# Projecting the first four tiles of a hybrid decoder layer as one batch of 512 tokens

## What was changed

The first NB = 4 tiles are no longer done one by one. Their transposes go into four banks, each holding two blocks of 128 features for all 512 tokens, and the projections then run on 512 tokens, by weight: gz, v, q and k, r, H, C, B. The attention and states of tiles 0 to 3 still follow one another, between the projections. The convolution of the four tiles is done on 512 columns. From tile 4 on the old step runs; the output projections of tiles 0 to 4 are made in steps 5 and 6. x of the first five tiles is loaded in the queue of the weights, ahead of them or between them; the w_in parts are ordered vg, qk, r, H, C, B. The vectors of w_ada are stored in another order, and their last six chunks, and the MLP weights loaded early, are issued at other steps. The sample tile is tile 9 instead of 6, and the 16 updates of its states are no longer in one run but spread between the other work of the step. Two more places for x lie in the space of the second stage's h2T.

The core of the diff:

```diff
+NB = 4
-SPOS = 6
+SPOS = 9
...
+VECS = (1, 0, 2, 4, 3, 5)
+MOD_AT = {6: 6, 7: 7, 8: 9, 9: 8, 10: 10, 12: 11}
...
+def late_outs(k):
+    return {5: (0, 1, None), 6: (2, 3, 4)}.get(k, (k - 2 if k > 6 else None, None, None))

 def pe_order():
-    for j in range(4):
+    yield "bT", 0
+    yield "bT", 1
+    yield "mod", 0
+    yield "bT", 2
+    yield "bT", 3
+    for j in (1, 2, 3):
         yield "mod", j
-    yield "T", 0
-    for k in range(NT):
+    yield "bgz", 0
+    yield "v", 0
+    yield "bgu", 0
+    yield "bgu", 1
+    for j in (1, 2, 3):
+        yield "v", j
+    for m in range(4):
+        yield "bqk", m
+    yield "r", 0
+    yield "r", 1
+    yield "att", 0
+    yield "r", 2
+    yield "r", 3
+    yield "bH", 0
+    yield "o", 0
+    yield "kv", 0
+    for c in (1, 2, 3):
+        yield "bH", c
+    yield "att", 1
+    yield "oT", 0
+    yield "T", 4
+    yield "bC", 0
+    yield "o", 1
+    yield "kv", 1
+    for c in (1, 2, 3):
+        yield "bC", c
+    yield "att", 2
+    yield "oT", 1
+    for k in range(NB, NT):
+        head, mid, end = late_outs(k)
         yield "gz", k
         yield "H", k
-        if k >= 2:
-            yield "out", k - 2
-        if k >= 1:
+        if head is not None:
+            yield "out", head
+        if k > NB:
             yield "att", k - 1
-        yield "C", k
+            yield "C", k
         yield "gu", k
         yield "v", k
-        if k == 1:
+        if k == NB:
+            yield "o", 2
+            yield "kv", 2
             yield "mod", 4
-        if k >= 1:
-            yield "o", k - 1
+            yield "bB", 0
+            yield "bB", 1
+            yield "mod", 5
+            yield "bB", 2
+            yield "att", 3
+            yield "oT", 2
+            yield "bB", 3
+            yield "sel", (4, 0)
+            yield "sel", (4, 1)
+            yield "C", k
+        yield "o", k - 1
+        if k == SPOS + 1:
+            yield "kvs", 0
+            yield "kvs", 1
+        else:
             yield "kv", k - 1
-        if k == 1:
-            yield "mod", 5
-            yield "sel", (4, 0)
+        if mid is not None:
+            yield "out", mid
+        if k == NB:
+            yield "sel", (5, 0)
+            yield "sel", (5, 1)
...
         yield "r", k
+        if k == SPOS + 1:
+            yield "kvs", 2
+            yield "kvs", 3
...
+                elif what == "bT":
+                    pe.wait_ge(in_cst, CONSTS_IN)
+                    pe.wait_ge(xn_ready, i + 1)
+                    for kc in range(8):
+                        c0 = (kc % 2) * 512 + i * 128
+                        t = pe.transpose(out=pbb[4 + kc // 2][:, c0:c0 + 128], in_=xn[i % 2][:, kc * 128:(kc + 1) * 128], identity=ident_b)
...
+                elif what == "bgz":
+                    b = take((what, i))
+                    pe.wait_ge(in_vg, 16)
+                    for q in range(4):
+                        emptied(("bT", q))
+                    group(b, pb[b][0:16, :], lambda kc: w_vg[:, kc, 512:528], lambda kc: hTb[:, kc, :], 8)
...
         def pool_order():
+            for n, j in ((0, None), (1, 0), (2, None), (3, 1), (None, 2)):
+                if n is not None:
+                    yield "x", n
+                if j is not None:
+                    yield "ada", j
             yield "clear", 0
-            for j in range(3):
-                yield "ada", j
-            yield "clear_qm", 0
             yield "w_in", 0
...
                 elif what == "w_in":
                     load_ada(3)
                     pool.dma_start(out=wmix[:, 0:4224], in_=w_vgd).then_inc(in_vg, 16)
+                    pool.dma_start(out=xr[NB], in_=xp[NB * 128:(NB + 1) * 128, :]).then_inc(in_xfirst[NB], 16)
+                    pool.dma_start(out=mix_chunk[4], in_=w_qkd).then_inc(in_qk, 16)
+                    pool.dma_start(out=mix_chunk[2], in_=w_rd).then_inc(in_r, 16)
                     pool.dma_start(out=mix_chunk[0], in_=w_Hd).then_inc(in_H, 16)
                     pool.dma_start(out=mix_chunk[1], in_=w_Cd).then_inc(in_C, 16)
-                    pool.dma_start(out=mix_chunk[2], in_=w_rd).then_inc(in_r, 16)
                     pool.dma_start(out=mix_chunk[3], in_=w_Bd).then_inc(in_B, 16)
-                    pool.dma_start(out=mix_chunk[4], in_=w_qkd).then_inc(in_qk, 16)
```

More of the change, by code:

```diff
@@ L26 @@
 NU = NBLK * NE
-VEC_SLOT = {0: 1, 1: 0, 3: 3, 4: 2}
+VECS = (1, 0, 2, 4, 3, 5)
+VEC_SLOT = {0: 0, 1: 1, 3: 2, 4: 3}
+ADA_SLOT = (0, 1, 2, 0, 1, 2, 1, 2, 0, 1, 2, 0)
+ADA_USE = [ADA_SLOT[:j + 1].count(ADA_SLOT[j]) for j in range(12)]
+MOD_AT = {6: 6, 7: 7, 8: 9, 9: 8, 10: 10, 12: 11}
 def V(apobj, dims):
@@ L179, in bank_uses @@
     for what, i in pe_order():
-        if what == "T":
+        if what in ("bgz", "bgu", "bqk", "bH", "bC", "bB") or (what in ("v", "r") and i < NB) or (what == "mod" and i in (4, 5)) \
+                or (what == "sel" and i[0] < 10):
+            use((what, i), FIRST[ring_first[0] % 5])
+            ring_first[0] += 1
+        elif what == "mod" and i < 4:
+            use(("mod", i), (0, 2, 3, 0)[i])
+        elif what == "bT":
+            if i == NB - 1:
+                for q in range(4):
+                    use(("bT", q), 4 + q)
+        elif what == "T":
             bank = 7 if i != NT else 2
@@ L185, in bank_uses @@
         elif what == "sel":
-            use(("sel", i), 0 if i[0] < 10 else next_up())
+            use(("sel", i), next_up())
         elif what == "out":
@@ L192, in bank_uses @@
             use(("att", i), 4)
-        elif what == "kv" and i == SPOS:
-            for m in range(8):
-                use(("kvs", m), (5, 1)[m % 2])
+        elif what == "kvs":
+            use((what, i), (5, 1)[i % 2])
         elif what == "up":
@@ L287, in build_program @@
         fg_row = fgv[:, :]
-        xr = [sb(f"xr{i}", [128, D]) for i in range(NX)]
+        xr5 = [sb(f"xr{i}", [128, D]) for i in range(NX)]
         xn = [sb(f"xn{i}", [128, D], BF16) for i in range(2)]
@@ L315, in build_program @@
         rl = [er[:, :], u_p[:, :, :].rearrange("p c t -> p (c t)")[:, 0:512]]
+        xr = [t[:, :] for t in xr5] + [h2x[:, i, :] for i in range(2)]
+        hTb = h2b.rearrange("p (k t) -> p k t", k=8)
+        f3, f4, f5 = [pre_chunk[i].bitcast(F32) for i in (3, 4, 5)]
+        z_b4, u_b4 = [a.rearrange("p (c t) -> p c t", c=4) for a in (f3, f4)]
+        elb, cumb, ekb = f3[:, 0:1024], f3[:, 1024:2048], f4[:, 0:1024]
+        mixTb = pre_chunk[0].rearrange("p (c t) -> p c t", c=8)
+        eqb = late[:, 0:1024]
+        v_b4 = late[:, 1024:2048].bitcast(BF16)
+        qinb = [tmpG[:, 512 * i:512 * (i + 1)].bitcast(BF16).rearrange("p (c t) -> p c t", c=2) for i in range(2)]
+        kinb = G[1][:, 0:512].bitcast(BF16).rearrange("p (c t) -> p c t", c=2)
+        gzb = er[0:16, :]
         ss = sb("ss", [128, 6])
@@ L338, in build_program @@
         in_dn = [sem(f"in_dn{e}") for e in range(NE)]
-        in_x = [sem(f"in_x{i}") for i in range(NX)]
-        out_x = [sem(f"out_x{i}") for i in range(NX)]
+        in_x = [sem(f"in_x{i}") for i in range(NX + 2)]
+        in_xfirst = [sem(f"in_xfirst{i}") for i in range(NB + 1)]
+        out_x = [sem(f"out_x{i}") for i in range(NX + 2)]
         in_sg, in_fg = sem("in_sg"), sem("in_fg")
@@ L375, in h_dst, with v_of, sr_of, er_of @@
             return h2T[(j // 2) % 2][:, kc, (j % 2) * 128:(j % 2 + 1) * 128]
+        def v_of(i):
+            return v_b4[:, 512 * i:512 * (i + 1)] if i < NB else v_bf[i % 2]
+        def sr_of(i):
+            return f5[:, 512 * i:512 * (i + 1)] if i < NB else sr[i % 2]
+        def er_of(i):
+            return flat(hin) if i < NB and i % 2 else er[:, :]
+        def mix_of(i, kc):
+            return mixTb[:, kc, part(i)] if i < NB else mixT[i % 2][:, kc, :]
+        def qin_of(i, hh):
+            return qinb[hh][:, :, part(i)] if i < NB else qinz[hh]
+        def kin_of(i):
+            return kinb[:, :, part(i)] if i < NB else kin
+        def eq_last(i, c):
+            t = 512 * c + 128 * i + 127
+            return eqb[:, t:t + 1] if i < NB else eq[i % 2][:, c, 127:128]
+        def gates(i):
+            return 1 if i < NB else i - NB + 2
+        def qins(i):
+            return 2 * (i - NB + 1)
+        def conv_no(i):
+            return i - NB + 1
+        U_SHIFTS = LAST - NB + 1
         RELU = {}
@@ L427, in tensor_program @@
                     pe.matmul(pb[b][:, :], lhsT=esel, rhs=modc[j % 2][:, :], start=True, stop=True).then_inc(full[b], 1)
+                elif what == "bT":
+                    pe.wait_ge(in_cst, CONSTS_IN)
[3 more added lines that the diff above has]
+                        t = pe.transpose(out=pbb[4 + kc // 2][:, c0:c0 + 128], in_=xn[i % 2][:, kc * 128:(kc + 1) * 128], identity=ident_b)
+                        if i == NB - 1 and kc % 2:
+                            t.then_inc(full[4 + kc // 2], 1)
+                    if i < NB - 1:
+                        t.then_inc(xn_read, 1)
                 elif what == "T":
```

(168 more changed lines are left out.)

458 lines of the change are left out of this document (307 added, 151 removed).

## The computation

```python
def layer(x, c, gla_state, conv_state, ...):
    mod = (silu(c) @ w_ada + b_ada)[:, None, :]            # D = 1024, six vectors of D
    sh1, sc1, g1, sh2, sc2, g2 = split(mod, 6, axis=-1)
    h = rmsnorm(x, norm1_g) * (1 + sc1) + sh1
    m, gla_new, conv_new = mixer(h, gla_state, conv_state, ...)
    x = x + g1 * m
    h = rmsnorm(x, norm2_g) * (1 + sc2) + sh2
    x = x + g2 * (square(relu(h @ w_up)) @ w_down)         # w_up (1024, 4096)
    return x, gla_new, conv_new

def mixer(h, gla_state, conv_state, ...):
    q, k, v, gz, r, bg, cg, hin = split(h @ w_in, ...)     # 256 256 512 16 512 512 512 512
    logd = log_sigmoid(gz @ w_gate_up + b_gate) / 16
    o, gla_new = gla_recurrence(q, k, v, logd, gla_state)  # S = diag(exp logd) S + k^T v, o = q S; 4 heads
    o = rmsnorm(o, gla_norm_g) * silu(r)
    u = cg * hin                                           # conv over 3 tokens, state carried
    yc = bg * (sum of w_conv[j] * u shifted by j)
    return concat([o, yc]) @ w_out, gla_new, last two rows of u
```

## The kernel as it stood

| what | value |
|---|---|
| time, median of 3 runs | 917.33 us (916.14 to 917.77) |
| the profiled execution: time, span of its slowest core | 916.39 us, 914.9 us |
| spans of the 8 cores | 907.2 to 914.9 us |
| TensorE (PE) busy | 826.0 us, 90% |
| weight loads of TensorE (PEld) | 575.9 us, 63% |
| VectorE (DVE), ScalarE (ACT), GpSimd (POOL) busy | 40%, 33%, 28% |
| the chain that ended last | PE 86%, DMA 6%, issue 2%, DVE 2% |
| HBM read, written | 96.65 MB, 20.12 MB |

### One profiled run, no edit

One profiled execution on the slowest core, in us unless ns is written; L12 is line 12 of the kernel. 1 busy time (PEld: TensorE's weight loads), 2 busy tenths in 40 slices (PEclk: granted clock), 3 DMA queues, 4 the chain that ended last, 5 costly groups with the idle time before them and its releaser, 6 DMA issues.

```text
span 914.9 us, 19944 instructions; the slowest of 8 cores (907.2 to 914.9 us)
## 1 busy us (share of the span) xinstructions
PE 826.0 (90%) x7386; PEld 575.9 (63%) x7386; DVE 367.3 (40%) x747; ACT 305.2 (33%) x798; POOL 258.3 (28%) x282
## 2 busy tenths in 40 slices
PE   0157799999899999998999999999999999999995
PEld 0135377767566777765656666666666666666663
DVE  0113246545655655663235324253242523434132
ACT  2002245454345645642223223232232222422121
POOL 4111345666556756661102002020010201002021
PEclk9988789999899999999999999999999999999998
DMA  9999416644276292149980202002020110201010
GB/s 174 194 172 173 77 47 194 141 107 117 48 195 141 85 186 82 61 103 178 181 167 24 70 1 93 1 25 70 1 92 1 37 57 1 93 1 47 1 44 28
DMA packets 16983, 80.28 MB, mean 88 GB/s; under 512 B 2020, under 2 KB 2804, under 8 KB 12152
## 3 DMA queue, kind: packets, MB, share of 16 engines
q0 software_dynamic: 5184, 37.78, 24.1%
q1 hardware_dynamic: 11704, 41.21, 13.7%
HBM read 96.65 MB, written 20.12 MB: 128 GB/s over the span
## 4 chain that ended last, share of the span: by engine, by line
PE 86%; DMA 6%; issue 2%; DVE 2%; ACT 2%; POOL 1%; another core or an unknown queue 1%; POOLq 0%; ACTq 0%; DVEq 0%
PE pb L399 54%; PE pb L564 26%; DMA wmix<-w_in_C 4%; DMA wpre<-w_ada 2%; PE pb L433 2%; PE pb L427 1%; PE pb L459 1%; DVE h2T L882 0%; PE pb L478 0%; PE pb L497 0%; PE pb L525 0%; PE pb L491 0%; PE pb L507 0%; PE pb L493 0%
## 5 line engine op out<-in xcount | busy, mean ns | idle before, releaser
L399 PE MATMUL pb<-hT,wmix 128*128 128x128 bf16 (+1 forms) x2312 | 149.4, 227 | 21.0 <-DMA wmix<-w_in_H 4.9
L1211 POOL TENSOR_TENSOR xr<-xr,tmpG 128x512 f32<-128x512 f32 x34 | 42.1, 1269 | 423.1 <-DVE tmpG L1003 423.1
L399 PEld LDWEIGHTS pb<-hT,wmix 128*128 128x128 bf16 (+1 forms) x2312 | 139.2, 101 | 28.9 <-issue 25.7
L399 PE MATMUL pb<-h2T,wpre 128*128 128x256 bf16 (+1 forms) x1152 | 124.8, 267 | 0.1
L399 PE MATMUL pb<-h2T,wmix 128*128 128x256 bf16 (+1 forms) x1152 | 124.8, 267 | 0.0
L399 PEld LDWEIGHTS pb<-h2T,wmix 128*128 128x128 bf16 x1152 | 107.7, 98 | 19.4
L399 PEld LDWEIGHTS pb<-h2T,wpre 128*128 128x128 bf16 x1152 | 107.4, 98 | 18.8 <-issue 0.2
L742 ACT ACTIVATE er<-pb 128x512 f32<-128x512 f32 x68 | 40.6, 597 | 235.1 <-PE pb L399 235.1
L1156 POOL TENSOR_TENSOR xr<-xr,tmpG 128x512 f32<-128x512 f32 x34 | 43.0, 1265 | 122.0 <-DVE tmpG L904 121.8
L742 ACT ACTIVATE u_p<-pb 128x512 f32<-128x512 f32 x68 | 40.6, 597 | 83.5 <-PE pb L399 83.5
L399 PE MATMUL pb<-wmix,hT 128*128 128x512 bf16 x272 | 67.1, 392 | 0.0
(11 more groups left out here) (153 smaller groups left out, 1145.4 us busy)
## 6 DMA issues: line engine op xcount, KB each, us to landing
wpre<-w_ada POOLq DMA_DIRECT2D x12, 1024.0 KB, 12.5
x_spill<-xr SPq DMA_DIRECT2D x17, 512.0 KB, 3.1
xr<-x_spill SPq DMA_DIRECT2D x17, 512.0 KB, 4.0
xr<-xp SPq DMA_DIRECT2D x16, 512.0 KB, 4.0
yp<-xr SPq DMA_DIRECT2D x16, 512.0 KB, 3.5
wpre<-w_up POOLq DMA_DIRECT2D x4, 1024.0 KB, 11.4
wmix<-w_up POOLq DMA_DIRECT2D x4, 1024.0 KB, 20.7
wmix<-w_down POOLq DMA_DIRECT2D x4, 1024.0 KB, 21.7
```

The lines of the kernel that those rows point to most:

```text
L399: m = pe.matmul(out, lhsT=lhsT(kc), rhs=rhs(kc), start=(kc == 0), stop=(kc == nk - 1))
L1211: pool.tensor_tensor(out=x[:, half * 512:(half + 1) * 512], in0=x[:, half * 512:(half + 1) * 512], in1=tmpG[:, half * 512:(half + 1) * 512 ...
```

## On the chip

Change in run time: -1.1%.

The kernel now takes 907.09 us (median of 4 runs) against 916.74 us before: a ratio of 0.9894, 95% interval 0.9875 to 0.9914, that is 9.7 us or 1.06% faster. The forecast was 889 us, with 876 us as its low end and 905 us as its high end. Medians here are over all runs, ratios and their intervals over those in which no group of four cores was granted a lower clock (of these four runs one, of 925.94 us, is left out).

The account below looks back on a forecast made before the run. Where the change acts, the kernel was taken to wait for weights, then for work done too late; later stages were TensorE's. 917.3 - 36 (batch) + 10 (waits, clock) - 3 (spread updates) = 888 us; forecast 889 us, range 876 to 905 us.

Parts of the forecast that it names:

- The batch starts no earlier: At the first projection: the same bytes come ahead of it, so its start was left at 48.6 us.
- TensorE's work from there to tile 5 is 79 us, with 10 us of waits and lower clock: Batch up to tile 5: 73 us of steps plus gate work, 79 us; 8 us for engine waits, 2 us for clock.
- Tile 5 began near 175 us before: Old kernel: tile 2 at 120.59 us, tile 6 at 193.56 us, 18.2 us a step, so tile 5 near 175 us.
- Three more output projections are owed, 11 us: At the start of tile 5: three more output projections than before still to do, 11 us, making 139 against 175 us.
- Spreading the sample's updates gives back 3 us: In the sample tile's step, where TensorE idled 5.5 of 25 us at clock 0.86: spreading the updates should return 3 us.
- The later stages are TensorE's and stay: In the stages after the mixing steps: TensorE sets their time, so they were taken as unchanged.

## Review

### Why the prediction was wrong: the batch gained nearly what was forecast, and later steps gave more than half of it back

The main cause of the gain is the batch. TensorE cannot project before 48.4 us either way. In the old kernel it then waited 15 us for weights up to 80 us and worked at a granted clock of 0.67 to 0.87 from 80 us to tile 2 (stretches of two cores); with the batch it waits 1.2 us in all from 48.4 to 93.9 us, at the full clock, and tile 5 begins at 134.3 instead of 168.3 us (medians of the eight cores), 33.9 us earlier. The main cause of the missing time is what came behind it: of the 33.9 us, 8.2 were left when the MLP began, though only 11 of them were owed; the largest piece that an experiment shows is 5.7 us in the last mixing step, through MLP weights loaded too late. The other large part of the change, the sample at tile 9, gains nothing: alone in the old kernel it made the time 924.6 us. No run has the batch without the new order of the loads, so what each of these two gives by itself is not shown.

The forecast had 37 us at tile 5, 29 us at the MLP's start and 889 us in the end. Point by point:

- *The batch starts no earlier.* Right: 48.38 against 48.60 us.
- *TensorE's work from there to tile 5 is 79 us, with 10 us of waits and lower clock.* The sum was 3 us too long (134.8 us on the slowest core, where it gave 138), and partly by luck: two errors cancel. The work was near 74 us (an estimate: 86.4 us less the waits and the longer products), because the forecast counted five steps of 18.2 us less their output projections, and that step was an average that held the sample tile's wait of 2.2 us and two gate products; a plain step took 17.2 us. Waits and lower clock came to 13 us, and the waits were not those of the state updates one after the other: 7.9 us were a single one, for the x of tile 5, which is loaded into the batch's place for h and so only when the batch is done. With ScalarE's square of it moved behind other work that wait was 0.8 us, but VectorE then waited for the square and TensorE for VectorE, 2.2 us; tile 5 began 4.2 us earlier and the kernel took 904.2 us, which the runs do not separate from 907.1.
- *Tile 5 began near 175 us before.* This term was 7 us too large. It was read from the slowest core, by taking four steps as equal: on that core tile 5 began at 173.2 us, and that core was 5 us behind the median at tile 2 already (120.6 against 115.6 us). The median core began tile 5 at 168.3 us. After the change the slowest core was level with the median at tile 5 (134.8 against 134.3 us) but 5.6 us behind it at the end (905.1 against 899.5 us), so what was gained on that core at tile 5 did not last. Why a core falls behind is not shown.
- *Three more output projections are owed, 11 us.* Right in size: the lead fell by 11.8 us up to tile 7. But the steps in which they are made also hold 4.2 us of waits for VectorE, for which the forecast had nothing; the fall is no larger because the old kernel had the sample tile's wait of 2.2 us and one gate product more in these steps.
- *Spreading the sample's updates gives back 3 us.* Wrong in sign. The step with the updates takes 35.4 instead of 32.2 us. On the cores of the two pages TensorE waits there for VectorE four times, 7.8 us in all, where it waited six times, 5.5 us in all; with a gate product that takes 1.90 us where another took 0.96 this makes up the 3.2 us. The order of the updates is not the cause: with them put back into one run the step took 34.7 us. Nor is the sample's new place by itself: in the old kernel with the sample at tile 9 it took 31.5 us. Why the waits grew stays open. From tile 7 to tile 11 the lead fell by 5.9 us; the other 2.8 us are the sample tile's own wait, which the old kernel had too, ahead of tile 7.
- *The later stages are TensorE's and stay.* This step failed, and it is the largest single one that an experiment shows. The change also moved the loads of MLP weights, which in the old kernel were tied to the sample tile. Two of them now fly when tile 13's result is stored to memory; the store takes 9.7 us instead of 3.2, the reload into its place is late, ScalarE waits for that ahead of tile 14's output, and TensorE waits 5.4 us and then works at a lower clock. The last mixing step takes 25.7 instead of 20.0 us. With only these loads issued one to two steps earlier it took 20.5 us on every core and the kernel 900.3 us, 6.8 us less.

So of the 18 us between forecast and result 3 were missing at tile 5 and 1 more at tile 7; 9 went from tile 7 to tile 11 (3 forecast as a gain, 3.2 in the step with the updates, 2.8 in the sample tile's own wait); 2 went up to tile 16, for a gate product of 1.9 us that the old kernel had made earlier; some 6 went in the last mixing step through the late loads, shown by taking them away and, in the old kernel, by bringing them in; 2.4 us came back after the MLP's start, for a reason that is not shown. These are differences of medians of single executions, good to 1 or 2 us each: four kernels with the same early steps began tile 5 at 134.3, 133.9, 133.0 and 132.6 us.

### What to carry to other kernels

When work is moved to another step, look at the loads that are tied to it: here two loads, issued among the last tiles, cost more than half as much as the whole change gained, because a store and reload that the next step needs took three times as long beside them. In the old kernel the same kind of delay, 13 us, fell where nothing waited for it, and cost nothing. Read the course of the median core beside that of the slowest before you count what can be removed: the slowest core was 5 us behind early in one kernel and late in the other. And before you count a wait on the critical engine as time to win, look for the next engine that waits for the same thing: here the wait was cut by 7.1 us, another of 2.2 us took its place, and 2.6 us were left a tile later.

### What the runs showed of the hardware

- A 512 KB store to memory, issued on SyncE's queue, landed in 9.7 and 11.6 us with two casting loads of 1 MB each under way on GpSimd's queue, in 13.0 and 14.4 us with three, and in 2.6 to 3.2 us with none.
- TensorE's granted clock fell behind a short wait: with a wait of 2.2 us ahead of tile 5 it was 1.00 of full speed from 126 to 130 us, which holds the wait, and 0.50, the lower of its two levels (1.2 GHz), from 132 to 134 us behind it, where products that took 2.51 us elsewhere took 4.01.
